# Rows of gates and gains for the end of a two-layer diffusion step: loaded from DRAM to all partitions in place of products of ones and diagonals

**Trace summary.** How to read it: one execution, slowest core, us unless ns; L and a number is a source line. 1 busy time by engine, 2 the same in 40 slices (tenths; PEclk the granted TensorE clock), 3 DMA queues, 4 the chain that set the end, 5 groups by cost and what they waited for, 6 DMA issues and landing times.

```text
span 1018.9 us, 13500 instructions
## 1 busy us (share of the span) xinstructions
PE 946.5 (93%) x5209; PEld 462.1 (45%) x5209; DVE 346.1 (34%) x862; ACT 253.1 (25%) x604; POOL 131.9 (13%) x151
## 2 busy tenths in 40 slices
PE   4899989999999999988779998999999999999895
PEld 3345535555533334333354554555554343433342
DVE  2231077531662122212152004755138222121227
ACT  2220055431411111111151103554132111111124
POOL 4131000001211111101024100000121111111101
PEclk9799999999999999999999999999999999999999
DMA  9960377688899999999985025867947999999994
GB/s 352 394 232 21 137 273 275 220 337 351 325 383 389 394 392 400 396 413 413 381 309 204 21 83 188 310 224 263 419 189 270 371 390 387 411 399 408 415 405 168
DMA packets 58568, 313.64 MB, mean 308 GB/s; under 512 B 6826, under 2 KB 9094, under 8 KB 27520
## 3 DMA queue, kind: packets, MB, share of 16 engines
q1 hardware_dynamic: 50208, 288.54, 72.7%
q0 software_dynamic: 7424, 21.01, 5.8%
q10 hardware_dynamic: 864, 3.15, 0.8%
HBM read 300.01 MB, written 17.26 MB: 311 GB/s over the span
## 4 chain that ended last, share of the span: by engine, by line
PE 74%; DMA 17%; DVE 3%; issue 2%; ACT 1%; SPq 1%; POOL 1%; ACTq 0%; POOLq 0%; DVEq 0%
PE psum L1145 15%; DMA arena<-in_w_up 9%; PE psum L1570 8%; PE psum L1211 8%; PE psum L1423 8%; PE psum L1395 4%; PE psum L1386 4%; PE psum L1058 3%; PE psum L1541 3%; PE psum L1506 3%; DMA arena<-in_w_ada 3%; PE psum L1518 3%; PE psum L1157 2%; DMA arena<-token_rows,row_i 2%; PE psum L1085 1%
## 5 line engine op out<-in xcount | busy, mean ns | idle before, releaser
L1145 PE MATMUL psum<-arena 128*64 128x512 f32 x480 | 220.3, 609 | 10.5 <-DMA arena<-in_w_up 10.4
L1148 PE MATMUL psum<-arena 128*64 128x512 f32 x480 | 220.5, 609 | 0.0
L1145 PEld LDWEIGHTS psum<-arena 128*64 128x64 f32 x480 | 65.6, 140 | 153.5 <-issue 150.5
L1211 PE MATMUL psum<-arena 128*64 128x512 f32 x480 | 110.9, 600 | 2.0 <-ACT arena L1740 0.9
L2209 DVE SCALAR_TENSOR_TENSOR arena<-arena,psum 64x512 f32<-64x512 f32 (+2 forms) x32 | 22.9, 714 | 240.6 <-ACT arena L1734 240.6
L1570 PE MATMUL psum<-arena 128*128 128x384 f32 x256 | 84.0, 488 | 0.6 <-PE psum L1570 0.6
L1423 PE MATMUL psum<-arena 128*128 128x384 f32 x256 | 83.4, 487 | 0.6 <-PE psum L1423 0.6
L1734 ACT ACTIVATE arena<-psum 64x512 f32<-64x512 f32 (+2 forms) x32 | 19.8, 618 | 246.2 <-PE psum L1148 224.6
L1148 PEld LDWEIGHTS psum<-arena 128*64 128x64 f32 x480 | 65.6, 140 | 0.0
L1423 PEld LDWEIGHTS psum<-arena 128*128 128x128 f32 x256 | 48.3, 190 | 34.6 <-issue 1.8
L1570 PEld LDWEIGHTS psum<-arena 128*128 128x128 f32 x256 | 48.2, 190 | 34.9 <-issue 2.5
(11 more groups left out here) (323 smaller groups left out, 1180.9 us busy)
## 6 DMA issues: line engine op xcount, KB each, us to landing
arena<-in_w_down SPq DMA_DIRECT2D x64, 1024.0 KB, 28.9
arena<-in_w_gate SPq DMA_DIRECT2D x64, 1024.0 KB, 26.6
arena<-in_w_up SPq DMA_DIRECT2D x64, 1024.0 KB, 27.5
arena<-in_w_ada SPq DMA_DIRECT2D x24, 2048.0 KB, 8.2
arena<-in_w_in SPq DMA_DIRECT2D x6, 2048.0 KB, 16.1
arena<-in_w_out SPq DMA_DIRECT2D x4, 2048.0 KB, 8.2
arena<-expert_rows SPq DMA_DIRECT2D x12, 512.0 KB, 11.1
arena<-in_w_in SPq DMA_DIRECT2D x2, 1664.0 KB, 14.0
```

What stands on the lines that cost most here:

```text
L1145: ins = nc.tensor.matmul(bank[b][0:MAIN, :], hg[:, k, 0:MAIN], row(wg[half], k), start=(k == 0), stop=(k == KD - 1))
L1148: ins = nc.tensor.matmul(bank[b][MAIN:P, :], hg[:, k, 0:MAIN], row(wu[half], k), start=(k == 0), stop=(k == KD - 1))
L1211: ins = nc.tensor.matmul(bank[6][MAIN * j:MAIN * j + MAIN, :], hidT[:, c, 0:MAIN], down_row(w[half], c)[:, 512 * j:512 * j + 512], start=( ...
```

**Starting point.**

| | before |
|---|---|
| median of 3 runs | 1019.36 us (1019.11 to 1020.76) |
| time of the profiled execution, its span | 1020.74 us, 1018.9 us |
| mean granted clock of TensorE, as a share of full | 0.98 |
| TensorE busy | 946.5 us (93%) |
| VectorE busy | 346.1 us (34%) |
| ScalarE busy | 253.1 us (25%) |
| GpSimd busy | 131.9 us (13%) |
| DMA | 313.64 MB, mean 308 GB/s |
| chain that ended last | TensorE 74%, DMA 17%, VectorE 3% |

**Reference program.**

```python
def _modulation(cond, w_ada, b_ada):
    return jnp.split(jax.nn.silu(cond) @ w_ada + b_ada, 6, axis=-1)
...
    sh1, sc1, g1, sh2, sc2, g2 = mod
...
    x = x + g2 * _grouped_moe(_modulate(x, n2, sh2, sc2), w_router, b_router, w_gate, w_up, w_down)
    return x
...
    y_prompt = _rms_norm(xc, final_norm_g)
    y_sample = _rms_norm(xs, final_norm_g)
```

**Modification.** The three rows are no longer made by the engines. After the last round of the modulation's product of the second layer, ScalarE's queue stores the four pieces of the two gate vectors, without bias, to a small DRAM tensor. SyncE's queue, behind the last expert weights and ahead of the loads of the experts' rows, issues four loads that each copy one row of 1024 values to all 128 partitions: the bias, the two gates and the norm's gain. VectorE adds the bias to the two gates just after the gates of unit 15, ahead of the y copy of unit 14. The diagonals, the six products (line 1246 issues one call for each) and the six copies go. VectorE also waits for the stores of the gates before it writes the router's weights over their source.

```diff
--- before.py
+++ after.py
@@ -40,10 +40,9 @@
 AHEAD = E_ALL
 END_PLACES = (4, 5, 6, 7)
 OUT_PIECES = 2
-GATE_ROW_PLACE, GAIN_ROW_PLACE = 13, 14
+END_ROW_PLACES = (13, 14)
 END_BANK = (0, 4, 2)
 END_ORDER = (1, 0, 2)
-ROW_BANK = (0, 1, 7, 0, 1, 7)
 LAST_ROWS = MAIN + TAIL
 SUM_BANK = (0, 1, 3, 4, 5, 6, 0, 1)
 SUMMED = 2
@@ -197,7 +196,7 @@
     return t
-def build(nc, a, outs, scratch, h_rows, y_rows):
+def build(nc, a, outs, scratch, h_rows, y_rows, gates):
     f32, i32 = mybir.dt.float32, mybir.dt.int32
     ALU, ACT, AX = mybir.AluOpType, mybir.ActivationFunctionType, mybir.AxisListType
@@ -276,7 +275,7 @@
         gain_row = wide[:, 0:D]
         end_hi = tiles(ring[:, 4 * SMALL:4 * SMALL + NT * D], NT)
         end_lo = tiles(ring[:, 6 * SMALL:6 * SMALL + NT * D], NT)
-        end_row = [gate_row[0], gate_row[1], gain_row]
+        bias_row = bias_flat[:, 2 * D:3 * D]
         slot_gate = xg[1]
         y_hi, y_lo = end_hi, end_lo
         spot_hot = tiles(latent_flat[:, 3840:4416], 2 * NT)
@@ -394,7 +393,7 @@
         act_step, dve_step = sem("act_step"), sem("dve_step")
         out_free, stored_y = sem("out_free"), sem("stored_y")
         stored, y_ready = sem("stored"), sem("y_ready")
-        diag_ready, row_ps, row_ready = (sem(n) for n in ("diag_ready", "row_ps", "row_ready"))
+        gates_stored, end_rows_in, gates_ready = (sem(n) for n in ("gates_stored", "end_rows_in", "gates_ready"))
         mix_gated, tile_gated, pair_gated, pair_ps = (sem(n) for n in ("mix_gated", "tile_gated", "pair_gated", "pair_ps"))
         acc_ps, end_std = (sem(n) for n in ("acc_ps", "end_std"))
         block = ctx.enter_context(nc.Block())
@@ -698,6 +697,15 @@
                     dst = outs[0][0, :, :] if t == 0 else outs[1][0, P * (t - 1):P * t, :]
                     sp.dma_start(dst, end_lo[:, t, :]).then_inc(stored_y, 16)
+            def end_rows():
+
+                sp.wait_ge(slot_free, max(loads.last(DEPTH - 1, p) for p in END_ROW_PLACES) + 1)
+                sp.wait_ge(gates_stored, 32)
+                sp.dma_start(bias_row, a["b_ada"][DEPTH - 1, 5 * D:6 * D].partition_broadcast(P)).then_inc(end_rows_in, 16)
+                for s in (1, 0):
+                    sp.dma_start(gate_row[s], gates.ap()[s, :].partition_broadcast(P)).then_inc(end_rows_in, 16)
+                sp.dma_start(gain_row, a["final_norm_g"].partition_broadcast(P)).then_inc(end_rows_in, 16)
+
             def spares_first(o):
                 if o == 0:
@@ -710,6 +718,7 @@
                 end_stores(1)
                 sp.wait_ge(stored_y, 32 * NT)
+            end_rows()
             for i in range(2):
                 sp.wait_ge(y_out[i], 16 * (E_ALL - SUMMED) // 2 * DEPTH)
             sp.wait_ge(slot_free, max(loads.last(DEPTH - 1, p) for p in END_PLACES) + 1)
@@ -875,7 +884,7 @@
                 def end_gates(again):
                     pool.wait_ge(y_mixed, 2 * NT * l + NT * again + 1)
-                    pool.wait_ge(row_ready, 6)
+                    pool.wait_ge(gates_ready, 2)
                     pool.tensor_tensor(end_hi[:, 0, :], end_hi[:, 0, :], gate_row[0], ALU.mult).then_inc(mix_gated, 1)
                 if l + 1 < DEPTH:
@@ -1235,17 +1244,6 @@
                     tail(1)
                 main(1).then_inc(down_ps, 1)
-            def gate_rows():
-
-                pe.wait_ge(hid_ready, unit_of(DEPTH - 1, LAST[0]) + 1)
-                for n in range(6):
-                    s, half = divmod(n, 2)
-                    pe.wait_ge(diag_ready, s + 1)
-                    if n >= 3:
-                        pe.wait_ge(row_ready, n - 2)
-                    nc.tensor.matmul(bank[ROW_BANK[n]], ones, end_row[s][:, 512 * half:512 * half + 512],
-                                     start=True, stop=True).then_inc(row_ps, 1)
-
             def x_tokens(t):
                 for k in range(KD):
@@ -1254,7 +1252,7 @@
             def x_early():
-                pe.wait_ge(row_ready, 6)
+                pe.wait_ge(hid_ready, unit_of(DEPTH - 1, LAST[0]) + 1)
                 x_tokens(0)
                 x_tokens(1)
@@ -1311,8 +1309,6 @@
                         down(l, units[i - 1])
                         if not steady:
                             settle(units[i - 1])
-                    if ends and u == LAST[0]:
-                        gate_rows()
                 if units[-1] == LAST[1] and l + 1 < DEPTH:
                     pe.wait_ge(routed, l + 1)
                     used[l] = pe.value_load(ctl[0:1, 0:1], min_val=0, max_val=1)
@@ -1677,6 +1673,11 @@
                 act.wait_ge(ada_ps, ADA_ROUNDS * l + r + 1)
                 act.wait_ge(fold_ps, ADA_ROUNDS * l + r)
                 nc.scalar.activation(ada_rows, bank[7], ACT.Copy).then_inc(ada_rows_ready, 1)
+                if (l, r) == (DEPTH - 1, ADA_ROUNDS - 1):
+                    act.wait_ge(ada_rows_ready, ADA_ROUNDS * DEPTH)
+                    for half in range(2):
+                        at = COND_COLS * (2 + half)
+                        act.dma_start(gates.ap()[:, 512 * half:512 * half + 512], ada_rows[at:at + 2, :]).then_inc(gates_stored, 16)
             def norm(n):
@@ -1755,7 +1756,7 @@
                     ins = nc.scalar.activation(y[MAIN:CAP, 256 * j:256 * j + 256], bank[7][TAIL * j:TAIL * j + TAIL, 0:256], ACT.Copy)
                 ins.then_inc(y_act, 1)
-            def experts(l, units, ends=False):
+            def experts(l, units):
                 copy_slots(unit_of(l, units[0]))
                 for i, u in enumerate(units):
@@ -1772,11 +1773,6 @@
                         copy_slots(unit_of(l, units[i + 1]))
                     if i:
                         y_copy(unit_of(l, units[i - 1]))
-                    if ends and u == LAST[0]:
-                        for n in range(6):
-                            s, half = divmod(n, 2)
-                            act.wait_ge(row_ps, n + 1)
-                            nc.scalar.activation(end_row[s][:, 512 * half:512 * half + 512], bank[ROW_BANK[n]], ACT.Copy).then_inc(row_ready, 1)
                 hidden_copy(unit_of(l, units[-1]))
                 y_copy(unit_of(l, units[-1]))
@@ -1864,7 +1860,7 @@
                         act.dma_start(h_rows.ap()[P * t:P * t + P, :], htok[t]).then_inc(h_stored[t], 16)
                 if l + 1 < DEPTH:
                     copy_rows(l + 1, 0)
-                experts(l, list(range(AHEAD)), ends=l == DEPTH - 1)
+                experts(l, list(range(AHEAD)))
                 if l == DEPTH - 1:
                     break
                 act.wait_ge(routed, l + 1)
@@ -1956,6 +1952,8 @@
                 each = [P, KD, 2, E_ALL]
                 w = w_r.unsqueeze(2).to_broadcast(each)
+                if l == DEPTH - 1:
+                    dve.wait_ge(gates_stored, 32)
                 v.tensor_tensor(w_rg, w, gain[:, 1, :, :].unsqueeze(3).to_broadcast(each), ALU.mult).then_inc(w_rg_ready, 1)
                 prod = work[:, 0:KD * COND_COLS]
                 st.did(v.tensor_tensor(prod.rearrange("p (k s e) -> p k s e", k=KD, s=2), w,
@@ -2234,8 +2232,8 @@
                     gate(unit_of(l, u))
                     if i + 1 < len(units):
                         copy_slots(unit_of(l, units[i + 1]))
-                    if ends and u == LAST[0]:
-                        gate_diagonals()
+                    if ends and u == LAST[1]:
+                        gate_biases()
                     if u == 0:
                         spare_units(l)
                     if i:
@@ -2244,16 +2242,11 @@
                     slot_gates()
                 y_copy(unit_of(l, units[-1]))
-            def gate_diagonals():
-
-                dve.wait_ge(slot_free, loads.last(DEPTH - 1, GATE_ROW_PLACE) + 1)
-                each = [P, KD, P]
-                final_gain = vec[:, 2, 16:16 + KD]
-                for s, by_feature in enumerate((mod[:, 5, :, 0], mod[:, 5, :, 1], final_gain)):
-                    if s == 2:
-                        dve.wait_ge(slot_free, loads.last(DEPTH - 1, GAIN_ROW_PLACE) + 1)
-                    v.tensor_tensor(tiles(end_row[s], KD), ident.unsqueeze(1).to_broadcast(each), by_feature.unsqueeze(2).to_broadcast(each),
-                                    ALU.mult).then_inc(diag_ready, 1)
+            def gate_biases():
+
+                dve.wait_ge(end_rows_in, 64)
+                for s in (1, 0):
+                    v.tensor_tensor(gate_row[s], gate_row[s], bias_row, ALU.add).then_inc(gates_ready, 1)
             def slot_gates():
@@ -2262,7 +2255,7 @@
                 st.did(v.tensor_reduce(is_ctx, last_sel[0:LAST_ROWS, 0:CTX], AX.X, ALU.max))
                 st.sync()
                 st.did(v.tensor_scalar(is_ctx, is_ctx, 0.0, None, ALU.is_gt))
-                dve.wait_ge(row_ready, 4)
+                dve.wait_ge(gates_ready, 2)
                 dve.wait_ge(xt_ps, unit_of(DEPTH - 1, LAST[1]) + 1)
                 st.did(v.tensor_tensor(slot_gate, gate_row[0], gate_row[1], ALU.subtract))
                 st.sync()
@@ -2295,7 +2288,6 @@
```

(4 more changed lines are left out.)

**Effect.** Run time went up by 1.1%.

| | before | changed | ratio (95% interval) |
|---|---|---|---|
| first measurement, median | 1019.47 us | 1030.68 us (1029.18 to 1033.76) | 1.0111 (1.0088 to 1.0133) |
| repeated beside other kernels | 1020.34 us | 1028.94 us (1026.90 to 1034.07) | 1.0083 (1.0055 to 1.0111) |

The change makes the kernel slower, by 8.6 and by 11.2 us in the two measurements, where I forecast 6.4 us. The profiled execution took 1029.18 us, with a span of 1027.4 us; it was the fastest of its four, while the profiled execution of the kernel before (1020.74 us) was about the slowest of its four. The two traces are therefore only 8.5 us apart in span.

A forecast was written before the change was run, and what follows sets the result against it. The prediction took the end as bound by the DMA stream of last weights and expert rows, then a serial chain from VectorE's y copy of unit 14: 1019.4 + 6.9 - 0.5 = 1025.8 us, range 1021.5 to 1028.5 us.

The forecast's parts named there:

- saved products of TensorE: Kernel's end: 5.4 us of products leave TensorE, which would only wait for weights; gain allowed 1 to 2 us, none surviving.
- the landing: Behind the last weights: 2.1 MB cost 5.1 us, rows land at 999 us, unit 14's y copy starts 6.9 us later.
- The expert rows came late: End of the DMA stream: expert rows land about 5 us later, near 1007.6 us; their mix, due at 1013 us, still finds them.
- repeated reads of the same 4 KB: Strongest counter-case: broadcasts land near 992 us, TensorE's saving counts about 2 us, time 1017 us; faster by over 0.2% given 0.08.
- so the chain moves as a whole: Behind unit 14's y copy: unit 15's transposes and down products wait for it, so the whole chain shifts by 6.9 us.
- a less crowded ending: Kernel's end, behind the y copy: a credit of 0.5 us subtracted from the forecast time.
- the stores of the gates: Attention stage: storing the gates to DRAM should cost under 1 us.

**Why the forecast had the right sign and the right wait, and was too small.**

**The main cause.** In the changed kernel VectorE, before it copies expert unit 14's output out of PSUM (the y copy), waits for rows that are the last thing in a DMA stream that is full anyway, and everything behind it waits with it. The trace shows VectorE idle for 11.76 us until the last broadcast landed, 22.1 us after its issue. Counted from the start of unit 14's transposes, the y copy starts at 28.81 us instead of 21.20 us. That is 7.61 of the 9.35 us that the changed kernel loses between those transposes and the last normalization. The kernel took 1030.68 us instead of 1019.47 us (ratio 1.0111, 1.0088 to 1.0133), and 1.0083 (1.0055 to 1.0111) when measured again.

**Right: saved products of TensorE are worth little here.** The forecast held that the 5.4 us of products taken off TensorE would be spent waiting. In the trace TensorE has the y of unit 14 ready 2.7 us sooner (18.48 us behind the transposes instead of 21.20 us), since it meets weights that have not landed. VectorE, which has to copy its half of it, then stands until 998 us. Even without that stop little could be won: with the wait for the rows moved behind the y copy, the last down weights of unit 15 let TensorE start 22.0 us behind the transposes, and in the kernel before the down products of unit 15 start at 22.8 us. My estimate from these rows is that the products cost the kernel before 0.8 us at most.

**Right, a little small: the landing.** The forecast put the landing at 25.6 us behind the transposes of unit 14 (999 us) and the y copy 6.9 us later than before; measured were 26.5 us and 7.6 us. The reasoning, 5.1 us for 2.1 MB at the rate of the stream, behind the weights, agrees with the runs: with the wait for the rows moved behind the y copy, the last row was there 5.05 us after TensorE took up the last down weights. With two rows of four the copy came 1.6 to 2.1 us sooner, for an expected 2.5 us, in a trace in which the weights ahead of them were about 1.0 us later. The expert rows came late as forecast and still found their mix: ScalarE took up all three tiles without a wait. The idea that repeated reads of the same 4 KB would be faster has no support: 400 to 429 GB/s flow in the changed kernel from 970 to 997 us, and in the kernel before 339 to 429 GB/s.

**The failed step: "so the chain moves as a whole", less 0.5 us for a less crowded ending.** The forecast took everything behind the y copy to be as long as before or shorter, and put what TensorE's clock does in the wait at nothing. The chain did not only move, it grew. TensorE, idle for 11.21 us, fell from 2.4 to 1.2 GHz (a granted clock of 0.50 from 994 us on), and the down products of unit 15 took 3.64 us instead of 1.93 us. From the y copy to the last normalization it is 20.12 us, not 18.38 us. With TensorE kept busy in the wait by products that nobody uses, the same stretch took 18.36 us, and the kernel 1027.67 us (ratio 1.0070, 1.0045 to 1.0094). The Trainium skill, TensorE: Matmul & The Clock Gate, section "Part 1: The HAM clock gate", says that the clock's default is the lower level and that activity releases it. The traces agree: 0.50 in the idle wait, 1.00 where it was filled. And the ending was not less crowded: VectorE's multiplication beside GpSimd's took 3.25 us in the changed kernel and 3.26 us in the one before. With the clock kept up the stretch was as long as before (18.36 and 18.38 us), so the 0.5 us of credit had no ground. The sum with the measured terms is 1019.4 + 7.6 + 1.7 = 1028.7 us, just above the forecast's range of 1021.5 to 1028.5 us and within the interval of the second measurement. The stores at the very end took 0.8 us longer in the profiled execution (5.4 us from the last normalization's end to the end of the span, 4.6 us before); in the other runs it was 4.2 to 5.0 us, so that I count this as variation. What else the first measurement holds, about 2 us, stays open: its trace is of the fastest of the four executions (1029.18 us; median 1030.68 us), and no trace shows what the slower ones lost. The second trace of the changed kernel, of an execution of 1031.51 us, is 2.2 us longer in span, and its transposes of unit 14 start 2.8 us later, so that difference lies ahead of the end.

**About half of the loss is the bytes, the other half their place in the queue.** With the loads issued ahead of the last down weights, VectorE waited 0.40 us, and the kernel took 1024.78 us (ratio 1.0044, 1.0023 to 1.0065). What stays is the stream, longer by 2.1 MB: now the weights land late, and the y copy comes 4.6 us later than before, 3.2 us of it by the landing and 1.4 us by TensorE's clock, which fell in the waits for weights. With the loads alone added to the kernel before, waited for by no engine that computes, the time was 1022.54 us (1.0016, 0.9993 to 1.0038), since only the expert rows came late, the last one by 4.7 us. The Trainium skill, DMA: Bandwidth & Descriptors, section "Queues, rings and completion order", has each DMA engine consume the descriptors of a ring in order. The traces agree: rows behind the weights left the weights alone (28.9 us from issue to landing in the median, 29.1 us without the rows), and rows ahead of them held up unit 14's down products by 3.2 us.

**The order on VectorE is not the cause.** With the wait moved behind the y copy of unit 14, TensorE ran unit 15 at full clock, and the kernel still took 1029.2 us (1.0097, 1.0066 to 1.0127). The wait for the rows then stood ahead of the next multiplication that TensorE needs; TensorE idled 10.43 us there, fell to half clock, and spent 8.37 us on products that take 5.42 us at full clock.

**Off the path, as far as the trace shows: the stores of the gates.** VectorE waited 0.2 us for them in the attention stage, and executions vary by more than that. The change's cost for these stores by itself was not measured.

**What to carry to other kernels.**

Where the DMA stream is full and everything computed waits for its end, a value that an otherwise waiting engine can make from data at hand is nearly free (0.8 us at most here, by my estimate), and one that is loaded costs its bytes at the rate of the stream, 5.1 us for 2.1 MB here. If it must be loaded, its place in the queue decides who waits; last in the queue was the worse of the two places tried here for something that an engine waits for in order. And when a wait opens in front of TensorE, add to its length what TensorE then loses by the lower clock: 1.7 us behind a wait of 11.2 us here, and 0.9 us behind one of 3.7 us in the kernel with the loads alone.

**What the runs showed of the hardware that I had not expected.**

- A wait removed in one place reopened at the next and took the clock with it. The half clock cost 1.7 us with the wait ahead of the down products of unit 15. With the wait moved it cost 3.0 us on the first products alone (8.37 us against 5.42 us), of which 2.1 us reached the last normalization.
- VectorE's multiplication of two SBUF operands (128x1024, line 2276) took 1.23 us alone and 3.25 us while GpSimd's of the same size (line 888, 3.31 us) ran. It ended 1.08 us after GpSimd's, nearly its own time alone, as if it had only begun then. In the kernel with the rows ahead, where another VectorE instruction started while GpSimd's ran, it was that one that took 3.33 us instead of 1.27 us, and it too ended 1.08 us after GpSimd's, which took 2.35 us. The Trainium skill, SBUF — State Buffer, section "Who interferes with whom", says that an instruction of VectorE with two SBUF inputs contends with one of GpSimd that reads SBUF; these rows agree.
- Issuing a load took the issuing engine more time while the queue was full: the six loads of expert rows took SyncE 0.33 to 0.67 us each in the kernel before, where nothing had been issued for 21 us, and one of them took 3.32 us in the changed kernel, behind the broadcasts. The four broadcasts took 0.34 to 2.14 us each, and four loads of down weights 7.22 us together. That the full queue is the reason is argued from these rows, not shown by a run of its own.
